# Four residual products and the gate diagonals moved from the last stage to the end of the experts' stage

**Profiler page.** One profiled execution on the slowest core, in us unless ns is written; L12 is line 12 of the kernel. 1 busy time (PEld: TensorE's weight loads), 2 busy tenths in 40 slices (PEclk: granted clock), 3 DMA queues, 4 the chain that ended last, 5 costly groups with the idle time before them and its releaser, 6 DMA issues. The chain is left out here.

```text
span 1683.7 us, 47319 instructions
## 1 busy us (share of the span) xinstructions
PE 1518.9 (90%) x19673; PEld 1126.3 (67%) x19673; DVE 928.1 (55%) x1855; ACT 693.9 (41%) x1585; POOL 210.7 (13%) x274
## 2 busy tenths in 40 slices
PE   5799998999977899986999989998999999998868
PEld 2578886779967888874666668887656565665433
DVE  6798762342115556648989957865151553444416
ACT  5444431012234454534767745532242433533311
POOL 0000000000034445314000000000000000000015
PEclk9799999999988999997999989999999999999989
DMA  9312224542133334213011024417858789999976
GB/s 369 113 63 94 93 86 159 202 157 76 50 106 118 110 117 138 88 53 122 20 44 51 7 92 176 163 66 306 347 190 340 279 330 418 413 419 419 364 246 250
DMA packets 115267, 305.34 MB, mean 181 GB/s; under 512 B 11010, under 2 KB 57682, under 8 KB 106074
## 3 DMA queue, kind: packets, MB, share of 16 engines
q1 hardware_dynamic: 93178, 244.95, 38.6%
q0 software_dynamic: 10336, 46.67, 7.8%
q10 hardware_dynamic: 11520, 10.49, 2.0%
HBM read 256.41 MB, written 45.67 MB: 179 GB/s over the span
## 5 line engine op out<-in xcount | busy, mean ns | idle before, releaser
L2767 PE MATMUL psum<-now_hidden,i_xm 128*32 128x256 f32 x4992 | 289.7, 384 | 13.4 <-DVE now_hidden L2877 12.4
L2767 PEld LDWEIGHTS psum<-now_hidden,i_xm 128*32 128x32 f32 x4992 | 161.0, 111 | 124.6 <-DVE now_hidden L2877 17.4
L2779 PE MATMUL psum<-now_down,i_hT 128*32 128x256 f32 x2464 | 148.8, 382 | 5.6 <-ACT now_down L2834 5.3
L2893 DVE TENSOR_TENSOR i_h<-i_silu,psum 128x128 f32<-128x128 f32 x78 | 22.4, 287 | 203.2 <-ACT i_silu L2827 201.5
L2779 PEld LDWEIGHTS psum<-now_down,i_hT 128*32 128x32 f32 x2464 | 80.2, 111 | 60.8 <-ACT now_down L2834 7.2
L2877 DVE COPY now_hidden<-raw_hidden 128x1024 f32 x168 | 104.6, 695 | 27.3 <-DMA raw_hidden<-in_w_up 19.1
L2817 ACT ACTIVATE i_xm<-psum,run_mod 128x128 f32<-128x128 f32 x163 | 63.0, 453 | 122.2 <-issue 83.2
L124 PE MATMUL psum<-hT_head,wm_head 128*128 128x512 f32 (+1 forms) x256 | 96.9, 379 | 11.2 <-DVE hT_rest L415 6.9
L1924 PE MATMUL psum<-dkT,f_qT 64*128 64x512 f32 (+1 forms) x384 | 89.7, 575 | 17.2 <-ACT f_E L1974 14.8
L1974 ACT ACTIVATE f_E<-psum,f_mx 128x1280 f32<-128x1280 f32 (+2 forms) x96 | 92.8, 971 | 18.8 <-DVE f_mx L2035 17.9
L124 PE MATMUL psum<-hT_head,wm_rest 128*128 128x512 f32 (+1 forms) x256 | 95.2, 372 | 0.0
(11 more groups left out here) (380 smaller groups left out, 3079.1 us busy)
## 6 DMA issues: line engine op xcount, KB each, us to landing
raw_hidden<-in_w_gate SPq DMA_DIRECT2D x22, 2048.0 KB, 24.0
raw_hidden<-in_w_up SPq DMA_DIRECT2D x22, 2048.0 KB, 30.9
raw_down<-in_w_down SPq DMA_DIRECT2D x22, 2048.0 KB, 21.2
wa_late<-in_w_ada POOLq DMA_DIRECT2D x16, 1024.0 KB, 5.7
yb<-i_y ACTq DMA_DIRECT2D x80, 128.0 KB, 10.4
wa<-in_w_ada SPq DMA_DIRECT2D x8, 1024.0 KB, 13.6
wt<-in_w_in SPq DMA_DIRECT2D x4, 2048.0 KB, 9.2
wm<-in_w_in SPq DMA_DIRECT2D x12, 512.0 KB, 4.3
```

The lines of the kernel that those rows point to most:

```text
L2767: last = nc.tensor.matmul(by_blocks(hidden_bank(s)[j * SUB:(j + 1) * SUB, :]), xm[u][:, k, s * SUB:(s + 1) * SUB], columns_of(now["hidden" ...
L2779: last = nc.tensor.matmul(down_bank(s)[j * SUB:(j + 1) * SUB, :], hT[s % 2][:, k * SUB:(k + 1) * SUB], now["down"][:, k, j * WIDE:(j + 1) ...
```

**Starting point.**

| what | value |
|---|---|
| median of 3 runs | 1686.23 us (1686.06 to 1686.39) |
| the profiled execution | 1685.53 us |
| its span in the trace | 1683.7 us |
| TensorE matmul busy | 1518.9 us (90%) |
| VectorE busy | 928.1 us (55%) |
| ScalarE busy | 693.9 us (41%) |
| GpSimd busy | 210.7 us (13%) |
| first work of the last stage | 1630.6 us |
| last TensorE product | ends at about 1676.3 us |

**Reference program.**

```python
def layer_norm(u, g, b):
    return normalize(u) * g + b

# t (tokens, 1024); y has two rows per token, each times its gate, added per token
y = yb.reshape(n_blocks * EXPERT_BLOCK, d)[dest] * g_s[:, None]
moe = jnp.zeros((n_tok, d), y.dtype).at[tok_s].add(y)
...
x = layer_norm(alpha * x + g2 * hier_moe(modulate(x, sh2, sc2), *moe_w), ln2_g[i], ln2_b[i])
```

**Change tried.** The two sets of diagonal matrices, `by_alpha` (identity times alpha) and `by_gate` (16 diagonals of gates), get fixed places in on-chip memory and are computed by GpSimd at the end of its part of the experts' stage, once SyncE's early loads have landed. TensorE computes the residual products of tiles 0 to 3 at the end of its own part of the experts' stage. It waits there for the early loads, for `by_alpha`, and for one small instruction each of ScalarE and VectorE behind their last blocks, since the products overwrite all eight PSUM banks. In the last stage TensorE begins with the gathered rows of tile 0, and VectorE no longer builds the diagonals.

```diff
@@ -2619,6 +2619,10 @@
     x1 = m.keep["x1"] = [nc.alloc_sbuf_tensor_at(f"j_x1{t}", [P, D], F32, offset=COLD + 4 * D * t) for t in range(TL)]
     rep_ln = m.keep["late_ln"] = nc.alloc_sbuf_tensor_at("j_rep_ln", [P, 2, D], F32, offset=COLD + 4 * D * TL)
     early = m.keep["early"] = m.sem("j_early", lasting=True)
+    after_ln = COLD + 4 * D * (TL + 2)
+    by_gate = m.keep["by_gate"] = nc.alloc_sbuf_tensor_at("j_by_gate", [P, 2, TL, P], F32, offset=after_ln)
+    by_alpha = m.keep["by_alpha"] = nc.alloc_sbuf_tensor_at("j_by_alpha", [P, P], F32, offset=after_ln + 8 * TL * P)
+    act_over, dve_over, scaled_ident, diagonal = (m.sem("i_" + n) for n in ("act_over", "dve_over", "scaled_ident", "diagonal"))
     WIDE = D // SUBS
     U2 = range(2)
     now = m.keep["now"]
@@ -2632,6 +2636,7 @@
     nothing = m.sb("i_nothing", [P, D // KD])
     m.top, m.limit = m.spare["choice"]
     xm = [m.sb(f"i_xm{u}", [P, KD, P]) for u in U2]
+    over = [m.sb(f"i_over{u}", [P, 1]) for u in U2]
     rep_g, run_mod, mod_ready = m.keep["rep_g"], m.keep["run_mod"], m.sem("i_mod_ready")
     routed, gate_loaded, first_kept = m.keep["routed"], m.keep["gate_loaded"], m.sem("i_first_kept")
     copied = {n: m.sem(f"i_{n}_copied") for n in now}
@@ -2749,6 +2754,12 @@
         pool.wait_ge(routed, 1)
         nc.gpsimd.memset(nothing[:, :], 0.0).then_inc(nothing_ready, 1)
         blocks(pool, start=lambda q, i, u: gather(q + 2, i + 1, u))
+        gate = m.keep["gate"]
+        pool.wait_ge(early, 16 * (TL + 1))
+        nc.gpsimd.tensor_scalar(by_alpha[:, :], ident, ALPHA, None, ALU.mult).then_inc(scaled_ident, 1)
+        nc.gpsimd.tensor_tensor(by_gate[:, :, :, :].rearrange("p j t n -> p (j t) n"), ident.unsqueeze(1).to_broadcast([P, 2 * TL, P]),
+                                gate[:, :, :].rearrange("p j t -> p (j t)").unsqueeze(2).to_broadcast([P, 2 * TL, P]), ALU.mult).then_inc(diagonal, 1)
+        pool.wait_ge(diagonal, 1)
 
     @block.tensor
     def _(pe):
@@ -2806,6 +2817,12 @@
                 pe.wait_ge(x_kept[0], 1)
             hidden(0, 0, 0, first, range(k, k + 1))
         blocks(pe, lambda q, i, u: turn_x(i + u, 1 - u), body)
+        pe.wait_ge(early, 16 * (TL + 1))
+        pe.wait_ge(scaled_ident, 1)
+        pe.wait_ge(act_over, 1)
+        pe.wait_ge(dve_over, 1)
+        for t in range(HELD):
+            add_residual(m, t)
 
     @block.scalar
     def _(act):
@@ -2861,6 +2878,7 @@
         gate(0, 0)
         ahead = [place_of(act, 0), place_of(act, 1)]
         nq = (blocks(act, block=body, end=store) + (SUBS - 1)) >> 2
+        nc.scalar.activation(over[0][:, :], m.keep["gate"][:, 0, 0:1], ACT.Copy).then_inc(act_over, 1)
         act.wait_ge(stored[0], ((nq + 1) >> 1) * (16 * SUBS))
         act.wait_ge(stored[1], (nq >> 1) * (16 * SUBS))
         act.sem_inc(all_stored, 1)
@@ -2921,33 +2939,44 @@
         ahead = [after, look(2)]
         mix(0, 0)
         blocks(dve, block=body)
+        nc.vector.memset(over[1][:, :], 0.0).then_inc(dve_over, 1)
     m.top = top
 
 
 
 
 
+HELD = 4
+
+
+def sums(m, t):
+
+    return m.psum[:, 2 * (t % HELD) * NC:2 * (t % HELD) * NC + D]
+
+
+def add_residual(m, t):
+
+    for c in range(2):
+        here = slice(c * NC, (c + 1) * NC)
+        m.nc.tensor.matmul(sums(m, t)[:, here], m.keep["by_alpha"][:, :], m.keep["x1"][t][:, here], start=True, stop=False)
+
+
 def combine(m):
-    nc, d, gate, row, ident = m.nc, m.dram, m.keep["gate"], m.keep["row"], m.keep["ident"]
+    nc, d, row, by_gate = m.nc, m.dram, m.keep["row"], m.keep["by_gate"]
     x1, rep_ln, early = m.keep["x1"], m.keep["late_ln"], m.keep["early"]
     m.top, m.limit = m.after_rows, COLD
     y1, y2, acc = ([m.sb(f"j_{n}{t}", [P, D]) for t in range(TL)] for n in ("y1", "y2", "acc"))
-    m.top, m.limit = COLD + 4 * D * (TL + 2), 229312
-    by_gate, by_alpha = m.sb("j_by_gate", [P, 2, TL, P]), m.sb("j_by_alpha", [P, P])
+    m.top, m.limit = COLD + 4 * D * (TL + 2) + 8 * TL * P + 4 * P, 229312
     st = m.sb("j_st", [P, 2, 6])
     mv, sd = ([m.sb(f"j_{n}{t}", [P, k]) for t in range(TL)] for n, k in (("mv", 2), ("sd", 1)))
     gathered, stored = ([m.sem(f"j_{n}{t}") for t in range(TL)] for n in ("gathered", "stored"))
-    diagonal, summed, std, own = (m.sem("j_" + n) for n in ("diagonal", "summed", "std", "dve_link"))
+    summed, std, own = (m.sem("j_" + n) for n in ("summed", "std", "dve_link"))
     stats, centred, inverted, scaled, dve_ready, pool_ready = (m.sem("j_" + n) for n in ("stats", "centred", "inverted", "scaled", "dve_ready", "pool_ready"))
     out = d["out"].rearrange("(t p) n -> t p n", p=P)
-    HELD = 4
     BY_POOL = (2, 3, 4, 5, 6)
 
     def pieces(t):
         return [slice(0, D)] if t < TL - 1 else [slice(0, NC), slice(NC, D)]
-
-    def sums(t):
-        return m.psum[:, 2 * (t % HELD) * NC:2 * (t % HELD) * NC + D]
 
     with nc.Block() as block:
         @block.sync
@@ -2977,42 +3006,31 @@
         @block.tensor
         def _(pe):
             halves = [slice(c * NC, (c + 1) * NC) for c in range(2)]
-            pe.wait_ge(diagonal, 1)
-            pe.wait_ge(early, 16 * (TL + 1))
-            def residual(t):
-                for here in halves:
-                    nc.tensor.matmul(sums(t)[:, here], by_alpha[:, :], x1[t][:, here], start=True, stop=False)
-
-            for t in range(HELD):
-                residual(t)
             for t in range(TL):
                 if t >= HELD:
                     pe.wait_ge(centred, t - HELD + 1)
-                    residual(t)
+                    add_residual(m, t)
                 pe.wait_ge(gathered[t], 32)
                 for here in halves:
-                    nc.tensor.matmul(sums(t)[:, here], by_gate[:, 0, t, :], y1[t][:, here], start=False, stop=False)
-                    nc.tensor.matmul(sums(t)[:, here], by_gate[:, 1, t, :], y2[t][:, here], start=False, stop=True).then_inc(summed, 1)
+                    nc.tensor.matmul(sums(m, t)[:, here], by_gate[:, 0, t, :], y1[t][:, here], start=False, stop=False)
+                    nc.tensor.matmul(sums(m, t)[:, here], by_gate[:, 1, t, :], y2[t][:, here], start=False, stop=True).then_inc(summed, 1)
 
         @block.vector
         def _(dve):
             link = Link(dve, own)
-            tt, stt = nc.vector.tensor_tensor, nc.vector.scalar_tensor_tensor
-            nc.vector.tensor_scalar(by_alpha[:, :], ident, ALPHA, None, ALU.mult)
-            tt(by_gate[:, :, :, :].rearrange("p j t n -> p (j t) n"), ident.unsqueeze(1).to_broadcast([P, 2 * TL, P]),
-               gate[:, :, :].rearrange("p j t -> p (j t)").unsqueeze(2).to_broadcast([P, 2 * TL, P]), ALU.mult).then_inc(diagonal, 1)
+            stt = nc.vector.scalar_tensor_tensor
             dve.wait_ge(early, 16 * (TL + 1))
 
             def measure(t):
                 for c in range(2):
                     dve.wait_ge(summed, 2 * t + c + 1)
-                    last = nc.vector.bn_stats(st[:, c, :], sums(t)[:, c * NC:(c + 1) * NC])
+                    last = nc.vector.bn_stats(st[:, c, :], sums(m, t)[:, c * NC:(c + 1) * NC])
                 link(last)
                 nc.vector.bn_aggr(mv[t][:, :], st[:, :, :].rearrange("p a b -> p (a b)")).then_inc(stats, 1)
 
             def centre(t):
                 dve.wait_ge(stats, t + 1)
-                stt(acc[t][:, :], sums(t), mv[t][:, 0:1], rep_ln[:, 0, :], ALU.subtract, ALU.mult).then_inc(centred, 1)
+                stt(acc[t][:, :], sums(m, t), mv[t][:, 0:1], rep_ln[:, 0, :], ALU.subtract, ALU.mult).then_inc(centred, 1)
 
             def shape(t):
                 dve.wait_ge(std, t + 1)
```

**Forecast.** TensorE was taken to set the last stage's pace, so only the start of the expert products counts: +8.5 for the barrier, -2.5 for the earlier start, +1.5 for a cold ramp, about +7.5 us; forecast 1693.5 us, range 1688.5 to 1696.

**Effect.** Run time went up by 0.51%.

| | before | after |
|---|---|---|
| median of 9 runs | 1686.06 us | 1694.17 us |
| ratio, 95% interval | | 1.0051 (1.0028 to 1.0073) |
| the profiled execution | 1685.53 us | 1691.33 us |
| its span | 1683.7 us | 1689.5 us |

The change makes the kernel slower by 0.51%, which is 8.6 us (4.7 to 12.3). The two profiled executions are 5.8 us apart. One run of the changed kernel took 4102.3 us at a granted clock of 0.384 and is left out of the ratio (the median without it is 1693.2 us), while one of 1704.4 us at 0.915 is in it.

The account below looks back on a forecast made before the run.

Parts of the forecast that it names:

- the barrier opens later: Barrier between the experts' stage and the last stage: residual products now ahead of it make it open about 8.5 us later.
- from the barrier to tile 0's first product: Start of the last stage: the expert products no longer wait for residuals and diagonals, so they start about 2.5 us sooner.
- second start at the low clock: Expert products in the last stage: TensorE idles while the gathers land, so a second cold ramp adds 1.5 us.
- TensorE is the last to arrive because it takes that long to get past the skipped blocks: Barrier of the experts' stage: TensorE arrives at 1629.5, after ScalarE at 1629.2, though its last product ended near 1619.
- the strongest way to the other side: End of the experts' stage: TensorE at the residuals by 1621, hidden under ScalarE's wait for stores; barrier stays, 1685.0 us.
- the one of +3 us: End of the experts' stage: TensorE gets to the residuals at about 1624.5, behind ScalarE's last issue; the sum is +3 us.
- The residuals take their 8.7 us there, cold: Between the skipped blocks and the barrier: residual products start near 1629.5 at low clock and take 8.7 us.
- GpSimd's diagonals fit into its idle time: GpSimd in the experts' stage: building the diagonals there fits into its idle time; no term in the sum.

**Why the prediction came out right, and which of its terms were off.**

Times of events are us from the start of a trace; "end part" is the time from the end of the last experts' product to the end of the kernel's last product.

The main cause of the measured slowdown is that the four tiles' residual products now stand ahead of the barrier on the engine that reaches it last. TensorE gets to the barrier at 1628.3 us, 0.3 us behind ScalarE, then drains for 9.3 us, and the barrier opens at 1637.8 us instead of 1629.7. Counted from the experts' last product that is 19.4 us instead of 10.7. With the residual products alone put back behind the barrier and GpSimd's diagonals left where they are, the drain took 8 ns, the barrier opened after 11.2 us again, and the kernel took 1681.9 us against 1684.6 for the kernel before in the same session (ratio 0.9982, 0.9963 to 1.0001). With one tile's products of the four ahead, the drain took 3.8 us.

The prediction said 1693.5 us (1688.5 to 1696), slower by over 0.2%; measured were 1694.17 us. Its sum, term by term, against the two traces:

| term | forecast | measured |
|---|---|---|
| the barrier opens later | +8.5 us | +8.7 us (from the experts' last product) |
| from the barrier to tile 0's first product | -2.5 us | -4.1 us (8.1 instead of 12.2) |
| second start at the low clock | +1.5 us | +2.3 us (36.6 us of products instead of 34.3) |
| sum | +7.5 us | +6.9 us |

- "TensorE is the last to arrive because it takes that long to get past the skipped blocks": right. The two branches of it that jump over unneeded blocks are recorded with 6.6 and 5.2 us before the change (5.9 and 5.1 after it), where the others have 0.07. The residuals started at 1628.3 us.
- "TensorE reaches the residuals by 1621 and they fit under ScalarE's wait for its stores", the strongest way to the other side: it didn't come, and its picture of ScalarE was wrong. ScalarE's last branch started at 1624.0 before the change and nothing followed for 4.8 us; its waits for the stores then passed in 82 and 17 ns. So it was not the stores that kept it but the jump, in the changed kernel until 1627.7. Since TensorE has to wait there for one instruction of ScalarE behind that jump, which ended at 1627.9, an earlier TensorE would have gained at most 0.4 us by this trace; neither this case nor the one of +3 us, for a TensorE that comes at about 1624.5, was open to the kernel as built.
- "The residuals take their 8.7 us there, cold": 9.3 us of drain. TensorE came 0.6 us sooner after the experts' last product than before the change, so the barrier opened 8.7 us later.
- "The start no longer waits for the residuals, -2.5": the mechanism was right, the size too small. Its estimate took the landing of the first gathers from the kernel before, 9.3 us behind the barrier (1639 against 1629.7); in the changed kernel they landed after 8.0 (1645.83 against 1637.8). VectorE had been building the diagonals beside the first gather and had stretched it from 1.02 to 2.62 us. Taking the diagonals off VectorE was credited with nothing but VectorE's own time. With the gate diagonals alone put back on VectorE, the first gather took 2.52 us and the end part grew by 2.3 us.
- "A second cold ramp, +1.5": also too small. TensorE idled for over 8 us between residuals and products, its granted clock went from 1.00 to 0.50 (2.4 to 1.2 GHz), and the first three pairs of records lost 2.25 us. With the products computed a second time while the gathers were under way, the clock stayed at 1.00 and the part behind the barrier was 1.6 us shorter, for 7 us more of work.
- "GpSimd's diagonals fit into its idle time": right. They ran from 1613.6 to 1617.8, 20 us ahead of the barrier.

The main mechanism was right; that the number came so close is in part luck. The errors of the second and the third term, 1.6 us too gloomy and 0.8 us too hopeful, partly cancel. The runs give +8.6 us (4.7 to 12.3), which holds both the sum forecast and the 6.9 us of the traces, and runs of the changed kernel at a clock above 0.95 alone lie between 1689.5 and 1700.2 us. What sets the few microseconds by which runs differ ahead of the last stage stays open; the experiments were not made for it.

**What to carry to other kernels.**

Work moved ahead of a barrier is free only on an engine that would have waited at the barrier. Look up when each engine reaches it; "idle" in the busy table can be an engine jumping over code or draining. And when work leaves the critical path, ask what its old place did for it: here the residuals filled the wait for the first gathers and warmed TensorE up, and both had to be paid again. A mixed change can hide a good half: the diagonals on GpSimd help, the products ahead of the barrier cost more than three times as much (8.0 us of the end part against 2.3).

**What the runs showed of the hardware.**

- A branch on TensorE over code that isn't needed was recorded with 5.0 to 6.8 us, twice in a row in each of the six traces, where branches that went on with the next block have 0.07 us. The same branches have 0.05 to 0.07 us in the records of VectorE and ScalarE, but behind the last one in the changed kernel VectorE's next instruction came 3.6 us later (1619.6 to 1623.2) and ScalarE's 4.6 us later (1623.0 to 1627.7).
- An indirect gather issued by GpSimd took 1.02 us alone and 2.5 to 2.6 us when VectorE had started a float32 product of two inputs in on-chip memory 0.5 to 0.65 us earlier. The Trainium skill (SBUF — State Buffer, the section "SBUF: two separate sides") says that the two engines share one pair of ports as an exclusive lock, and that an instruction of VectorE with two inputs in on-chip memory takes it only against an instruction of GpSimd that reads that memory. The trace agrees with the lock: both stretched gathers, which take their row numbers from there, ended 0.8 to 0.9 us after VectorE's instruction. Under "Who interferes with whom" the same section reports that in a probe a `tensor_tensor` of VectorE, the kind used here, did not stall a DMA; here it did, and the measurement decides. The kernel before has the pair once more: a gather at 1647.97 took 1.89 us beside an instruction of VectorE with both large inputs in on-chip memory (to 1649.03), while one at 1646.72 took 0.94 us beside an instruction that read one of its two large inputs from PSUM. Which part of a gather waits isn't shown.
- The eight residual products took 8.75, 9.37, 9.64, 9.04 and 8.90 us in five traces from a start at 0.50, and 7.10 us at 1.00 throughout: a cold start costs 1.7 to 2.5 us for the same work.
